# Down-projection bias through a gate matrix, tile-wise transposes of x, gathers in another order and an earlier store

## The diff under test

The down bias is no longer added in the blocks. The gates of each token are laid out as a 128 x 32 matrix by expert, transposed, and multiplied with `b_down`, for all tokens at once: four tiles with two matmuls each, three parts stacked on 96 rows (gate lead x bias lead, gate lead x bias rest, gate rest x bias lead). The result is added to the residual `hbuf` during block 0. `gates()` moves ahead of the ranking's extra blocks, and the rest piece of block 0's first weight chunk moves ahead of the second one-hot. At the start, the norm is done in pairs of tiles, the transposes run tile by tile over eight banks, and the copies alternate between ScalarE and VectorE. In the loop, the rows of the block before are stored ahead of chunk lead 9 instead of behind it. After the loop, the gathers of tiles 2 and 3 are issued first.

```diff
-        bparts = sb("bparts", 3 * D, BF16, 96)
+        bparts = sb("bparts", 2 * D, BF16, 96)
 ...
+        for k in range(KD):
+            plan(("xT", k), (2 + k) % 8)
-        for k in range(KD):
-            plan(("xT", k), 2 + k % 2)
 ...
# GpSimd
+            for r in range(3):
+                pool.dma_start(dbraw[NE * r:NE * (r + 1), :], a["b_down"][0]).then_inc(dbraw_in, 16)
 ...
             for m in range(NT * NK):
-                t, k = m // NK, m % NK
+                t, k = (m // NK + NT - NPE) % NT, m % NK
 ...
-                pool.indirect_dma_start(yg[m], None, y_d,
-                                        bass.IndirectOffsetOnAxis(ap=slot_a[:, t, k:k + 1], axis=0)).then_inc(yg_in[m], 16)
+                pool.indirect_dma_start(yg[NK * t + k], None, y_d,
+                                        bass.IndirectOffsetOnAxis(ap=slot_a[:, t, k:k + 1], axis=0)).then_inc(yg_in[NK * t + k], 16)
 ...
# TensorE
-            pe.wait_ge(x_norm, NT)
+            for t in range(NT):
+                pe.wait_ge(x_norm, t + 1)
+                for k in range(KD):
+                    o = bank[uses["xT", k][0]]
+                    ins = pe.transpose(o[:, t * P:(t + 1) * P], xbuf[:, t, k * P:(k + 1) * P], ident)
+                    if t == NT - 1:
+                        ins.then_inc(full_of(("xT", k)), 1)
+
             for k in range(KD):
-                o = empty(("xT", k))
-                for t in range(NT):
-                    ins = pe.transpose(o[:, t * P:(t + 1) * P], xbuf[:, t, k * P:(k + 1) * P], ident)
-                ins.then_inc(full_of(("xT", k)), 1)
-
-            for k in range(KD - 2, KD):
                 taken(pe, ("xT", k))
 ...
+            pe.wait_ge(grep_ready, 1)
+            o = empty("gt")
+            for t in range(NT):
+                ins = pe.transpose(o[0:96, t * P:(t + 1) * P], grep[:, t].rearrange("p r e -> p (r e)"), ident)
+            ins.then_inc(full_of("gt"), 1)
 ...
+            def down_bias(t):
+                key = ("db", t)
+                b, _ = uses[key]
+                empty(key)
+                if t == 0:
+                    pe.wait_ge(dbst_ready, 1)
+                    taken(pe, "gt")
+                for q in range(2):
+                    ins = pe.matmul(bank[b + q], gst[:, t * P:(t + 1) * P], dbst[:, q * 512:(q + 1) * 512], start=True, stop=True)
+                ins.then_inc(full_of(key), 1)
 ...
             def expert_block(i):
 ...
+                else:
+                    down_bias(2)
                 gate_up(i, 1, 0)
                 gate_up(i, 1, 1)
+                if first:
+                    down_bias(3)
 ...
                 pe.wait_ge(free[4], i + base_use[4])
-                bias_rows(2 * D, 4, True)
                 down(i, 0, 0, i, 10)
 ...
             turn_rows(0, 0)
+            down_bias(0)
+            down_bias(1)
             turn_rows(0, 1)
 ...
# ScalarE
-            for k in range(KD):
+            for k in range(0, KD, 2):
                 act.activation(xnT[:, k, :], filled(act, ("xT", k)), ACT.Copy, scale=gcols[:, k:k + 1]).then_inc(free_of(("xT", k)), 1)
 ...
+            act.wait_ge(dbraw_in, 16 * 3)
+            act.activation(dbst, dbraw, ACT.Copy).then_inc(dbst_cast, 1)
 ...
                 lead(i, 8)
-                lead(i, 9)
                 if not first:
                     store_rows(i - 1, before_of(i, 5) + 1)
+                lead(i, 9)
 ...
                 lead(0, c)
+            act.activation(gst, filled(act, "gt")[0:96, :], ACT.Copy).then_inc(gst_cast, 1)
 ...
# VectorE
-            dve.wait_ge(x_sq, NT)
-            inv_rms(stat[:, 0:NT], NT, D)
-            for t in range(NT):
-                dve.tensor_scalar(xbuf[:, t, :], xbuf[:, t, :], s_rs[:, t:t + 1], None, ALU.mult).then_inc(x_norm, 1)
-            dve.wait_ge(x_norm, NT)
+            for t0 in range(0, NT, 2):
+                dve.wait_ge(x_sq, t0 + 2)
+                inv_rms(stat[:, t0:t0 + 2], 2, D, t0)
+                for t in range(t0, t0 + 2):
+                    dve.tensor_scalar(xbuf[:, t, :], xbuf[:, t, :], s_rs[:, t:t + 1], None, ALU.mult).then_inc(x_norm, 1)
+            dve.wait_ge(gain_in, 16 * 3)
+            for k in range(1, KD, 2):
+                dve.tensor_scalar(xnT[:, k, :], filled(dve, ("xT", k)), gcols[:, k:k + 1], None, ALU.mult).then_inc(free_of(("xT", k)), 1)
 ...
+            rows = slice(NE, 2 * NE)
+            dve.wait_ge(dbst_cast, 1)
+            dve.tensor_tensor(dbst[rows, :], dbraw[rows, :], dbst[rows, :].bitcast(F32), ALU.subtract).then_inc(dbst_ready, 1)
 ...
+            def gates():
+                dve.wait_ge(gate_exp, NT)
+                step(dve.reciprocal(gsum[:, :], gsum[:, :]))
+                step(dve.tensor_tensor(gate, gate, gsum[:, :].unsqueeze(2).broadcast_to([P, NT, NK]), ALU.mult))
+                step(dve.tensor_tensor(ptmp, pick, gate.unsqueeze(3).broadcast_to([P, NT, NK, NE]), ALU.mult))
+                step(dve.tensor_reduce(grep[:, :, 0, :], ptmp.rearrange("p t k e -> p t e k"), X, ALU.add))
+                dve.tensor_copy(grep[:, :, 1:3, :], grep[:, :, 0, :].unsqueeze(2).broadcast_to([P, NT, 2, NE])).then_inc(grep_ready, 1)
+
+            def add_down_bias(t):
+                b, _ = uses[("db", t)]
+                filled(dve, ("db", t))
+                dve.tensor_tensor(hbuf[:, t, :], psum[:, 512 * b:512 * (b + 2)], hbuf[:, t, :], ALU.add).then_inc(free_of(("db", t)), 1)
 
             row_onehot(0, oh0, oh0_ready)
             dve.tensor_copy(ids[:, 1:2], filled(dve, "ids0")[:, 0:1]).then_inc(free_of("ids0"), 1)
+            gates()
 ...
+            rest_of(0, 0)
             row_onehot(1, oh1, oh1_ready)
 ...
+            dve.wait_ge(gst_cast, 1)
+            dve.tensor_tensor(gst[2 * NE:3 * NE, :], filled(dve, "gt")[2 * NE:3 * NE, :], gst[2 * NE:3 * NE, :].bitcast(F32),
+                              ALU.subtract).then_inc(free_of("gt"), 1)
 ...
                     rest_rows(0, 0)
+                    rest_of(0, 1)
                     rest_rows(0, 1)
+                    pick_bias(0)
                     rest_of(0, 2)
                     rest_of(0, 3)
-                    gates()
+                    add_down_bias(0)
+                    add_down_bias(1)
+                    late_slots()
 ...
-            for c in range(2):
-                rest_of(0, c)
-            pick_bias(0)
```

More of the change, by code:

```diff
@@ L148, in build @@
         hbuf = tiles(area(96, 16), NT)
-        bsplit = area(32, 12)
+        bsplit = area(32, 8)
         NW = 3
@@ L187, in build @@
         NYG = NT * NK
-        yg = [area(at, 4) for at in (112, 116, 120, 124, 128, 132, 136, 140, 0, 4, 8, 12, 32, 36, 40, 44)]
+        yg = [area(at, 4) for at in (0, 4, 8, 12, 32, 36, 40, 44, 112, 116, 120, 124, 128, 132, 136, 140)]
         yb = [area(at, 4) for at in (48, 52, 144, 148)]
@@ L238, in build @@
         extra, before = after(P, NE), after(16, NE)
-        extra2 = after(P, NE)
+        extra2 = area(26, 1)[0:NE, 0:P]
         xbase, vneg, rk01, gfc = after(NE), after(NT), tiles(after(2 * NT), 2), after(KD)
@@ L247, in build @@
         wr = tiles(after(KD * NE), KD)
-        assert late[0] <= 75 * KB
-        top_i = tiles(typed("top_i", 75, NT * 8, U32), NT)
+        assert late[0] + NT * 8 <= 72 * KB
+        top_i = tiles(after(NT * 8).bitcast(U32), NT)
         evals = area(168, 1)[:, 0:NE + 16]
@@ L254, in build @@
         ids = typed("ids", 171, 4, I32)
+        gst = typed("gst", 192, S, F32R)[0:96, :]
+        dbst = typed("dbst", 72, D, F32R)[0:96, :]
+        dbraw = area(28, 4)[0:96, :]
+        grep = area(78, 2)[:, 0:NT * 96].rearrange("p (t r e) -> p t r e", t=NT, r=3)
         ohe = typed("ohe", 172, P, BF16)[0:96, :]
@@ L284, in build @@
         bias_cast, bias_rest = sem("bias_cast"), sem("bias_rest")
+        dbst_cast, dbst_ready, grep_ready, gst_cast, dbraw_in = (
+            sem(n) for n in ("dbst_cast", "dbst_ready", "grep_ready", "gst_cast", "dbraw_in"))
         wring_in = [sem(f"wring{i}_in") for i in range(NW)]
@@ L426, in build @@
         plan("xe", 4)
+        plan("gt", 6)
+        for t, b in enumerate((2, 4, 4, 4)):
+            plan(("db", t), b)
         base_use = list(count)
@@ L610, in _ @@
                 pool.dma_start(bsplit[NE * r:NE * (r + 1), 0:2 * D], a["b_gate_up"][0]).then_inc(bsplit_in, 16)
-                pool.dma_start(bsplit[NE * r:NE * (r + 1), 2 * D:3 * D], a["b_down"][0]).then_inc(bsplit_in, 16)
             pool.wait_ge(pool_step, 1)
@@ L1063, in chunk_products, with bias_rows @@
                 ins.then_inc(e_used, 1)
-            def bias_rows(c0, b, start):
+            def bias_rows(c0, b):
                 for q in range(2):
-                    pe.matmul(bank[b + q], ohe[:, :], bparts[:, c0 + q * 512:c0 + (q + 1) * 512], start=start, stop=False)
+                    pe.matmul(bank[b + q], ohe[:, :], bparts[:, c0 + q * 512:c0 + (q + 1) * 512], start=False, stop=False)
+            def down_bias(t):
[8 more added lines that the diff above has]
```

(33 more changed lines are left out.)

## What the kernel has to compute

```python
xn = rmsnorm(h, norm_attn_g[l])            # then proj = xn @ w_in[l]
...
top_vals, top_idx = lax.top_k(logits, K)   # K = 4
gates = jax.nn.softmax(top_vals, axis=-1)
...
def expert_block(args):                    # 128 gathered rows of one expert
    xi, e = args
    gu = xi @ w_gu[e] + b_gu[e]
    gate = jnp.minimum(gu[:, 0::2], SWIGLU_LIMIT)
    up = jnp.clip(gu[:, 1::2], -SWIGLU_LIMIT, SWIGLU_LIMIT)
    glu = gate * jax.nn.sigmoid(gate * SWIGLU_ALPHA)
    return ((up + 1.0) * glu) @ w_down[e] + b_down[e]
...
out = jnp.zeros((N + 1, D)).at[row_tok].add(yb * row_w[:, None])   # gate x expert output, summed
h = h + out; return rmsnorm(h, norm_final_g)
```

## Where the time went without the edit

| | us |
|---|---|
| median of 3 (lowest, highest) | 1960.68 (1960.53, 1961.53) |
| the profiled execution | 1958.13, span 1956.4 |
| PE busy | 1866.5 (95%) |
| DVE busy | 1510.2 (77%) |
| ACT busy | 1167.0 (60%) |
| chain that ended last | PE 87%, DVE 8%, issue 2%, ACT 2%, DMA 1% |
| line 1061 (expert weight products) in that chain | 54% |
| line 1067 (bias rows) in that chain | 2% |
| granted TensorE clock, mean | 0.981 |

### Its profile

One profiled execution on the slowest core, in us unless ns is written; L12 is line 12 of the kernel. 1 busy time (PEld: TensorE's weight loads), 2 busy tenths in 40 slices (PEclk: granted clock), 3 DMA queues, 4 the chain that ended last, 5 costly groups with the idle time before them and its releaser, 6 DMA issues.

```text
span 1956.4 us, 25405 instructions
## 1 busy us (share of the span) xinstructions
PE 1866.5 (95%) x8428; PEld 1445.2 (74%) x8432; DVE 1510.2 (77%) x2015; ACT 1167.0 (60%) x1245; POOL 154.3 (8%) x181
## 2 busy tenths in 40 slices
PE   5989989999899997999999999999999999999995
PEld 4766564446788886888888888888888888888883
DVE  4223397887643456999999999999999999999996
ACT  4423324444653323777777777777777777777772
POOL 2000000000000004300000000000000000000014
PEclk9989999999999997999999999999999999999998
DMA  7921213002123335999999999999999999999967
GB/s 217 344 86 43 87 44 129 1 1 87 44 87 128 129 128 180 381 410 403 398 381 371 383 383 376 381 381 376 380 381 383 378 377 381 383 374 382 381 254 279
DMA packets 153110, 522.93 MB, mean 267 GB/s; under 512 B 12347, under 2 KB 17627, under 8 KB 151938
## 3 DMA queue, kind: packets, MB, share of 16 engines
q1 hardware_dynamic: 134208, 454.65, 62.0%
q0 software_dynamic: 14096, 50.70, 7.4%
q10 hardware_dynamic: 4754, 16.92, 2.1%
HBM read 492.79 MB, written 34.68 MB: 270 GB/s over the span
## 4 chain that ended last, share of the span: by engine, by line
PE 87%; DVE 8%; issue 2%; ACT 2%; DMA 1%; DVEq 0%; another core or an unknown queue 0%; SPq 0%; POOL 0%; ACTq 0%; POOLq 0%
PE psum L1061 54%; PE psum L936 9%; PE psum L783 8%; PE psum L1067 2%; PE psum L953 2%; PE psum L1042 1%; PE psum L1049 1%; PE psum L816 1%; PE psum L748 1%; DVE work L1543 1%; PE psum L883 1%; DVE work L1526 1%; DVE v L1525 1%; PE psum L834 1%; PE psum L828 1%
## 5 line engine op out<-in xcount | busy, mean ns | idle before, releaser
L1750 DVE TENSOR_TENSOR wl<-arena,wh 128x2048 fp32r<-128x2048 f32 x384 | 870.1, 2287 | 72.2 <-ACT wh L1345 72.2
L1345 ACT ACTIVATE wh<-arena 128x2048 fp32r<-128x2048 f32 x384 | 736.5, 1919 | 248.2 <-PE psum L1061 226.2
L1061 PE MATMUL psum<-wh,xgh 128*128 128x512 f32 x1024 | 335.5, 409 | 0.0
L1061 PE MATMUL psum<-wl,xgh 128*128 128x512 f32 x1024 | 317.1, 391 | 0.0
L1061 PE MATMUL psum<-wh,xgl 128*128 128x512 f32 x1024 | 316.4, 390 | 0.0
L1061 PEld LDWEIGHTS psum<-wl,xgh 128*128 128x128 f32 x1024 | 192.7, 188 | 41.9
L1061 PEld LDWEIGHTS psum<-wh,xgl 128*128 128x128 f32 x1024 | 192.5, 188 | 41.6
L1061 PEld LDWEIGHTS psum<-wh,xgh 128*128 128x128 f32 x1024 | 188.4, 189 | 39.9
L1061 PE MATMUL psum<-wh,hTh 128*128 128x512 f32 x512 | 167.3, 408 | 1.5 <-DVE hTl L1759 1.5
L1061 PE MATMUL psum<-wl,hTh 128*128 128x512 f32 x512 | 158.0, 390 | 0.0
L1061 PE MATMUL psum<-wh,hTl 128*128 128x512 f32 x512 | 158.0, 390 | 0.0
(11 more groups left out here) (293 smaller groups left out, 2735.2 us busy)
## 6 DMA issues: line engine op xcount, KB each, us to landing
arena<-in_w_gate_up_dram SPq DMA_DIRECT2D x256, 1024.0 KB, 7.2
arena<-in_w_down_dram SPq DMA_DIRECT2D x128, 1024.0 KB, 6.9
arena<-in_w_in_dram SPq DMA_DIRECT2D x14, 2048.0 KB, 7.7
y_d<-arena ACTq DMA_DIRECT2D x32, 512.0 KB
y_d<-arena POOLq DMA_DIRECT2D x8, 1024.0 KB, 12.7
skew_d<-rv_d POOLq DMA_DIRECT2D x1, 5120.0 KB, 23.5
arena<-skew_d POOLq DMA_DIRECT2D x2, 2048.0 KB, 9.1
arena<-in_w_branch_diff_dram SPq DMA_DIRECT2D x2, 2048.0 KB, 8.4
```

The costliest lines, as they stand in the source:

```text
L1061: ins = pe.matmul(bank[b + q], x[:, k0 + k, :], w[:, k, q * 512:(q + 1) * 512], start=(first and k == 0 and x is xh and w is h), stop=(las ...
L1345: act.activation(wh[slot_of(i, pos, NSP)], raw[r], ACT.Copy).then_inc(wh_ready, 1)
L1750: dve.tensor_tensor(wl[r], raw[r], wh[slot_of(i, pos, NSP)].bitcast(F32), ALU.subtract).then_inc(wl_ready, 1)
```

## Forecast, written ahead of the run

The prediction took TensorE to bound the expert loop, an unbroken run of matmuls. Its sum was 1960.7 - 14.1 + 2.3 + 1.0 + 0.5 - 4.7 - 1.0 = 1944.7 us, range 1940 to 1951.

## Timing with the edit

Run time went down by 0.71%.

| | before | changed |
|---|---|---|
| median, us (lowest, highest; 5 runs each) | 1960.53 (1955.0, 1961.53) | 1944.78 (1941.72, 1948.6) |
| span of the profiled execution, us | 1956.4 | 1942.2 |
| PE busy, us | 1866.5 | 1853.1 |
| DVE busy, us | 1510.2 | 1517.7 |

The ratio of the changed kernel to the one before is 0.9929, with a 95% interval of 0.9917 to 0.9940: 13.9 us less (11.8 to 16.3). Single executions of one kernel lie 6.5 to 7 us apart here, so terms of one or two microseconds are read from stretches of the traces.

A forecast was written before the change was run, and what follows sets the result against it.

The forecast's parts named there:

- The loop: Expert loop: one pair of bias rows taken out of each of 32 blocks, 32 x 0.44 = 14.1 us less.
- VectorE and the DMA have room: Expert loop: VectorE busy 279 of 300 us, DMA at 379 GB/s; a shorter block should go through whole.
- The rival by which VectorE would hold the block at its old length: Expert loop: VectorE, at 93%, keeps the block from getting shorter; part of the 1966 us case; slower had chance 0.03.
- What is done once for the down bias: Once: matmuls and transposes 2.3 us more on TensorE; before the first block 1.0 more, and 0.5 for the bias split.
- The start: Start: early norms and copies on two engines begin the projection near 20.5 instead of 25.21, 4.7 us less, kept afterwards.
- The strongest rival of the prediction: VectorE holds the block, the head waits for weights, work before the first block costs 5 us: about 1966; slower 0.03.
- The end: After the loop: a store one lead sooner lets the gathers of rows begin sooner, 1.0 us less.

## Afterwards

### Why the forecast time was met, and which of its terms were off

The main cause of the measured gain of 13.9 us is one pair of bias matmuls less in each of 32 blocks, in a loop that TensorE bounds: the block fell from 35.92 to 35.44 us, 32 x 0.48 = 15.4 us. With one pair put back into each block, and all else as changed, the block took 35.90 us and the kernel 1960.85, 15.9 us more.

- **The loop: 14.1 us forecast from 0.44 us a pair, about 15.4 measured.** The mechanism was right, the term slightly small. The forecast took 0.44 us where the pair that went takes 0.45. Nor is that all: twelve and twelve products with the pair between took 2.74 or 2.75 + 0.45 + 2.74 us in the kernel before and 2.72 + 0.45 + 2.74 with the pair put back, and without a pair between them they take 5.45, so the break itself cost 0.01 to 0.04 us.
- **VectorE and the DMA have room: right.** VectorE's busy time rose from 279 to 281 us in 300, the DMA rate from 379 to 384 GB/s, and TensorE stayed busy throughout. The rival by which VectorE would hold the block at its old length did not come.
- **What is done once for the down bias: 3.8 us forecast (2.3 of matmuls, 1.0 and 0.5 of waits), about 5.1 to 5.7 measured.** Without any down bias the kernel was 5.7 us faster by time (uncertain by 4.3), and 5.1 by its stretches. The matmuls were priced rightly (0.47 us a pair). This part of the sum was too small, because it had no term for the four additions of the bias to the residual, 1.2 us each on VectorE, inside block 0. Each delays the weight rests behind it, and TensorE waited. With the additions cut to one column that stretch was 3.4 us shorter and had no waits. Ahead of the first product the whole cost was 1.7 us (1.6 to 2.6 over the traces), less than the 3.1 us that its four transposes and first four matmuls took on TensorE there.
- **The start: 4.7 us forecast, "which the matmuls behind it keep". This step failed with the start alone, and is open in the changed kernel.** The projection did start 4.5 us sooner. In the profiled changed kernel the next stage began 2.8 us sooner, as the projection ran at a lower granted clock (0.83 from 20 to 30 us). The kernel before had such a stretch just behind the projection, and at the last square of the residual the lead was 4.35 us again. But with that start alone in the old kernel the gain was 1.4 us (from 3.1 faster to 0.4 slower), which excludes 4.7, and with the start put back in the changed kernel the loss was 3.1 us, uncertain by 4.3. What can take the lead away is seen in the trace with the start alone. ScalarE casts the first large weight chunk before it empties the projection's PSUM bank; the chunk landed at 27.8 us, TensorE waited 3.16 us for the bank, and the 32 matmuls behind took 2.9 us more at a granted clock of 0.72. Over the six traces with the new start the chunk landed between 25.3 and 27.8 us, and in four of them the second half of the projection waited 1.1 to 3.2 us; in both traces with the old start ScalarE never waited for the chunk. The landing does not decide everything: the kernel with one-column additions had it at 26.7 us and still the earliest last square, 737.99. The strongest rival of the prediction named this wait, and I gave it too little weight. The Trainium skill, in "PSUM — Partial Sum Buffer", section "Engine vs sequencer instructions", says that the queue of ScalarE is strictly first in, first out; the trace with the start alone agrees: the copy that would have freed the bank ran only at 29.97, behind the 2.19 us of casts.
- **The end: 1.0 us forecast for the earlier store, none seen** (34.5 against 34.4 us from the last products on). No run put the store alone back, and the same stretch took 34.4 to 36.2 us in the traces with the earlier store and 34.5 and 35.1 in those with the old one, so a microsecond would not show. The gathers did start sooner, and GpSimd was ready 0.92 us before the last store had landed. But the landing itself stayed. And in the profiled changed kernel the chain of waits goes through neither the store nor the second gather, but through one of the first gathers, which took 7.31 us to land, and VectorE's four additions of 1.3 us behind it. Gathering in the old order, the earlier store kept, changed nothing that can be seen in the time.

That the forecast of 1944.7 lies beside the measured median of 1944.78 is partly luck. The forecast takes 16.0 us off; the medians differ by 15.75, but the ratio gives 13.9 (11.8 to 16.3), as the medians of the old kernel differ by a few microseconds from one set of runs to the next (1957.7 to 1960.5). The two profiled executions differ by 14.2 us: the loop gives 15.4 (14.1 forecast), the work done once costs 5.6 (3.8 forecast; 1.6 ahead of the first product and 4.0 in block 0, with the 3.1 us that the loop gives in that stretch taken out), the start gives 4.35 (4.7) and the end 0.1 (1.0). The loop's surplus covered most of what was missing in the work done once. How much of the start's gain stays in the changed kernel on average stays open: the ratio, less the other terms, leaves about 4 us, uncertain by more than 2, and the run with the start put back allows anything from about 0 to 7. The rival's 1966 us takes 5 us for the work before the first block and leaves the other terms out; with the 2.3 and 0.5 more and the 1.0 less it would be 1967.5. It did not come either way.

### What to carry to other kernels

Where one engine is busy without a gap, an instruction taken out of its stream is worth its pace in the chain, times its count, and putting it back by itself proves it. Work that is moved out of a loop to be done once has to be priced on every engine: here the eight matmuls cost what was expected, and four additions of 1.2 us on an engine 93% busy cost 3.4 us of waiting, more than all the matmuls. A stage that starts sooner is worth only what its next inputs allow; look for the wait that was hidden just behind the old start, a load's landing above all, and for what stands ahead of the freeing copy in its engine's order.

### What the runs showed of the hardware that was not expected

- A bias pair on 96 rows in bfloat16 cost 0.45 us, and a pair of the same width in float32r on 128 rows 0.454 us (13.62 us for 60 matmuls). The Trainium skill, in "TensorE: Matmul & The Clock Gate", section "Step-by-step: what each phase is for", says of the loading of the stationary operand that its time goes by the columns and that the row count does not matter. The trace agrees: a load of 128 float32 columns took 0.187 us at the shortest on 96 rows, and 0.188 on 128.
- The same 32 projection matmuls took 7.14 us in one stretch and 10.02 us right behind a wait of 3.16 us, with a mean granted clock of 0.72 from 30 to 41 us, so part of that stretch was at 1.2 GHz and not at 2.4. In both traces with the old start, where the projection ran without that wait, all 64 matmuls took 14.05 us at a granted clock of 1.00. A wait is not needed for the slower stretch, though: in the changed kernel the 64 matmuls ran without one and took 15.7 us, with a granted clock of 0.83 from 20 to 30 us.
- The landing time of the same first weight chunk varied by 2.5 us from one trace to the next with an unchanged start of the load queue (its first issue came at 2.7 us each time).
